# Layer 0 attention of a two-layer trunk: stacked halves, slabs spread over the head steps

## The chip, the cores and the metric

One core of one Trainium2 chip runs the whole program. The metric is device microseconds of one execution; the time before is the median of 3 runs. "Slab" is used below for the product of one 1024 x 128 block of weights with the 512 tokens of activations, which are kept transposed (features in partitions, tokens in columns).

## The reference

A decoder trunk of two layers on x (512 tokens x 1024), all float32. The change touches layer 0:

```python
proj = rmsnorm(x, norm_mix_e) @ w_in_e        # 1024 x 2312: qa ka va fa qb kb vb
log_f = log_sigmoid(fa + b_f); F = cumsum(log_f)          # one gate per A head
out_a = causal_attention(qa, ka, va, bias=F[t] - F[s])    # 8 heads of 64
out_b = window_attention(qb, kb, vb, sinks, rel_bias)     # 8 heads of 64, 2 kv heads, window 128
x = x + concat(out_a, out_b) @ w_out_e
x = x + square(relu(rmsnorm(x) @ w_mlp1)) @ w_mlp2
```

Layer 1 has a sparse attention (C) and a latent attention (D), an output projection and an MLP of the same size; a last norm follows.

## The kernel before

Every float32 operand of a large product is split into a high half, rounded to fp32r, and a low half, the rest. A product is then three matmuls (`product`, L573 to L575): high x high, low x high, high x low. ScalarE makes the high halves (`copy`, L954), GpSimd those low halves of weights (`split`, L1287) and VectorE those low halves of activations (`sub`, L1414).

Weights come in slabs through two buffers: SyncE loads slab n into `raw`, ScalarE rounds it into `wh` (`split_slab`), GpSimd subtracts into `wl`, TensorE runs 8 tiles x 3 matmuls of 512 columns into a PSUM bank (`slab`). Slab n+2 is split when slab n has been used. VectorE takes a finished slab out of its bank (`take_slab`, L1455: times the norm factor into `tbuf`), ScalarE rounds it to its place (`projected`), VectorE subtracts the low half (`projected`).

Layer 0 has 19 input slabs in the order of `slab_plan`: fa (8 columns wide), ka0 to ka3, qa0 to qa3, va0 to va3, kb, vb, qb0 to qb3. Slab n uses bank 4 + n % 4. Values (va, vb) are transposed on TensorE (`turn_values`). The gate (`forget_gate`) runs on VectorE and ScalarE after slab 0: exp, log, and a scan (L1540). All 19 slabs come first; the scores of heads 0 and 1 are put ahead of and behind the last of them. Then the heads follow (0 to 7 are A, 8 to 15 are B), in steps s that handle three heads at a time:

- TensorE (`heads`): `scores(s+2)`, `values(s)`, `turn_probs(s+1)`.
- VectorE: low halves of the transposed probabilities of s, `maxima(s+2)` (L1588), `normalise(s+1)` (L1607), low half of the output of s.
- ScalarE: high halves of the transposed probabilities of s, exponentials of s+2 (L1132), high half of the output of s.
- GpSimd: `prepare(s+3)`: the gate rows of an A head, or the low half of the bias strip of a B head.

Each engine takes its instructions in program order. The scores of an A head are, for each of 4 blocks of 128 queries (128, 384, 256 and 512 columns): one product of the gate rows (L691), three products of 64 rows for q and k (L573 to L575), and a bf16 mask (L694). Those of a B head are two products with the bias strip (L675, L676) and three of 64 rows. `turn_probs` (L742) transposes 10 blocks of probabilities of an A head into banks 3, 4 and 5, and 7 blocks of a B head into banks 3 and 4. `values` is three products for each of 4 key tiles, with all 128 columns of a pair of heads of which one half is used. The output projection (8 slabs, `out_projection`) reads `xh` and `xl`; it begins with 7 tiles of its first slab ahead of the values of the last head. The MLP follows.

The change and the steps of the prediction touch: `slab_plan`, `pj` (the bank of a slab), `pt_parts` and `pt_banks` (the banks of the transposed probabilities), `scores`, `turn_probs`, `values`, `out_projection`, `projected`, `forget_gate`, `heads`, `prepare`, and the loops of each engine that call them.

## Time and profile before

| | |
|---|---|
| median of 3 runs | 1320.89 us (1316.92 to 1330.01) |
| profiled execution, span from first to last instruction | 1328.7 us; it has no other time of its own |
| mean granted TensorE clock | 0.965 of 2.4 GHz |
| TensorE busy | 1278.8 us (96%), 5905 matmuls |
| VectorE, ScalarE, GpSimd busy | 703.6 (53%), 489.5 (37%), 511.8 us (39%) |
| chain that ended last | PE 83%, DVE 10%, ACT 3%, issue 2% |
| moved from HBM | 97.91 MB, 75 GB/s over the span |

How to read it: PE is TensorE, PEld its weight loads, DVE VectorE, ACT ScalarE, POOL GpSimd, SP SyncE. L573 is line 573 of the kernel before. Matmuls are pipelined, so the listed length of one (0.39 us for 512 columns) is longer than the distance to the next (0.227 us); lengths of stretches are taken from starts. The granted clock is a share of 2.4 GHz: 0.50 is the lower level. A line that belongs to a helper (L954, L1414) stands for many places; the tile names tell which.

### The profile page before, as it was taken

To read this page: it belongs to the slowest core of one execution; us is meant where nothing else is said; L and a number is where in the kernel's file an instruction comes from. 1 tells how busy PE (TensorE), PEld (TensorE's weight loads), DVE (VectorE), ACT (ScalarE), POOL (GpSimd) and SP (SyncE) were. 2 spreads that over 40 slices of the span, in tenths; PEclk is the share of its full clock that TensorE was granted. 3 is DMA by queue.
4 is the path that set the end of the run, shared out by engine and by line. 5 is a ranking of instruction groups with operands and counts; after the bars stand their busy time and mean duration, and the time that the engine had idled before them with its cause. 6 is when DMAs were issued, how large, how long until landed. Compare 5 with 4: busy or idle time off the path is not lost.

```text
span 1328.7 us, 16277 instructions
## 1 busy us (share of the span) xinstructions
PE 1278.8 (96%) x5905; PEld 1034.2 (78%) x5905; DVE 703.6 (53%) x1068; ACT 489.5 (37%) x884; POOL 511.8 (39%) x257
## 2 busy tenths in 40 slices
PE   6999899999999999999999899899999999999997
PEld 4788678787888888888777578677878888888886
DVE  5743576566426235155556889465664262351554
ACT  5423455433223223134334268453432232221332
POOL 1445321044444444445522355110444444444441
PEclk8999799999999999999879979799999999999998
DMA  5333000133333333333321100000333333333332
GB/s 147 82 95 92 19 17 17 41 98 93 95 95 96 97 97 104 97 95 95 79 64 48 48 17 25 17 25 1 97 93 95 95 96 97 100 103 95 95 95 79
DMA packets 188955, 100.84 MB, mean 76 GB/s; under 512 B 8710, under 2 KB 186161, under 8 KB 188898
## 3 DMA queue, kind: packets, MB, share of 16 engines
q1 hardware_dynamic: 188754, 100.02, 26.5%
q8 instruction: 35, 0.57, 0.2%
q14 instruction: 22, 0.18, 0.0%
q10 hardware_dynamic: 144, 0.07, 0.0%
HBM read 97.91 MB, written 2.16 MB: 75 GB/s over the span
## 4 chain that ended last, share of the span: by engine, by line
PE 83%; DVE 10%; ACT 3%; issue 2%; POOL 1%; DMA 1%; SPq 0%; ACTq 0%; DVEq 0%; POOLq 0%
PE bank L573 26%; PE bank L575 25%; PE bank L574 25%; PE bank L742 2%; DVE probs L1607 2%; DVE score L1666 2%; DVE best L1662 1%; DVE sqsum L1462 1%; ACT probs L1132 1%; PE bank L702 1%; DVE probT_l L1414 1%; PE bank L675 1%; PE bank L612 1%; PE bank L691 1%; DMA raw<-in_w_in_e 0%
## 5 line engine op out<-in xcount | busy, mean ns | idle before, releaser
L1287 POOL TENSOR_TENSOR wl<-raw,wh 128x1024 fp32r<-128x1024 f32 (+1 forms) x174 | 423.3, 2433 | 615.5 <-ACT wh L954 615.5
L573 PE MATMUL bank<-ur,wh 128*128 128x512 f32 x1024 | 399.3, 390 | 0.0
L574 PE MATMUL bank<-ur,wh 128*128 128x512 f32 x1024 | 398.4, 389 | 0.0
L575 PE MATMUL bank<-ur,wl 128*128 128x512 f32 x1024 | 398.4, 389 | 0.0
L954 ACT ACTIVATE wh<-raw 128x1024 fp32r<-128x1024 f32 (+1 forms) x174 | 183.7, 1056 | 581.0 <-PE bank L575 579.3
L574 PEld LDWEIGHTS bank<-ur,wh 128*128 128x128 f32 x1024 | 192.2, 188 | 40.5 <-issue 0.5
L573 PEld LDWEIGHTS bank<-ur,wh 128*128 128x128 f32 x1024 | 192.2, 188 | 40.4 <-issue 0.5
L575 PEld LDWEIGHTS bank<-ur,wl 128*128 128x128 f32 x1024 | 192.2, 188 | 39.7
L1561 DVE TENSOR_TENSOR xT<-bank,xT 128x512 f32<-128x512 f32 x64 | 44.2, 691 | 226.7 <-PE bank L575 226.7
L573 PE MATMUL bank<-xh,wh 128*128 128x512 f32 (+1 forms) x368 | 150.8, 410 | 7.9 <-DVE xl L1468 4.6
L1414 DVE TENSOR_TENSOR ur<-sq,ur 128x512 fp32r<-128x512 f32 x64 | 129.1, 2017 | 44.8 <-ACT ur L954 44.8
L574 PE MATMUL bank<-xl,wh 128*128 128x512 f32 (+1 forms) x368 | 147.0, 400 | 0.0
L575 PE MATMUL bank<-xh,wl 128*128 128x512 f32 (+1 forms) x368 | 146.9, 399 | 0.0
L573 PEld LDWEIGHTS bank<-xh,wh 128*128 128x128 f32 (+1 forms) x368 | 70.0, 190 | 29.9 <-issue 13.8
L1552 DVE TENSOR_TENSOR tbuf<-bank,rstd 128x512 f32<-128x512 f32 x64 | 44.2, 691 | 92.1 <-PE bank L575 91.7
L1132 ACT ACTIVATE probs<-bank,negmax 128x256 f32<-128x256 f32 (+5 forms) x128 | 63.8, 506 | 76.0 <-DVE negmax L1588 75.9
L575 PEld LDWEIGHTS bank<-xh,wl 128*128 128x128 f32 (+1 forms) x368 | 70.2, 191 | 16.8 <-issue 1.2
L574 PEld LDWEIGHTS bank<-xl,wh 128*128 128x128 f32 (+1 forms) x368 | 70.1, 190 | 15.9 <-issue 1.6
L1462 DVE TENSOR_TENSOR sqsum<-sqsum,sq 128x512 f32<-128x512 f32 x36 | 66.1, 1836 | 24.6 <-ACT sq L979 22.8
L1588 DVE TENSOR_REDUCE negmax<-bank 128x1 f32<-128x256 f32 (+5 forms) x128 | 55.2, 461 | 44.5 <-PE bank L575 28.1
L573 PE MATMUL bank<-ur 128*128 128x512 f32 (+10 forms) x116 | 52.5, 453 | 8.1 <-DVE tbuf L1656 5.2
L1414 DVE TENSOR_TENSOR probT_l<-bank,probT_h 128x512 fp32r<-128x512 f32 (+1 forms) x88 | 48.3, 598 | 16.0 <-ACT probT_h L954 15.6
(192 smaller groups left out, 1448.4 us busy)
## 6 DMA issues: line engine op xcount, KB each, us to landing
raw<-in_w_mlp SPq DMA_DIRECT2D x128, 512.0 KB, 3.9
raw<-in_w_in_e SPq DMA_DIRECT2D x18, 512.0 KB, 3.8
raw<-in_w_in_o SPq DMA_DIRECT2D x10, 512.0 KB, 3.8
raw<-in_w_out_e SPq DMA_DIRECT2D x8, 512.0 KB, 3.9
raw<-in_w_out_o SPq DMA_DIRECT2D x8, 512.0 KB, 3.8
strip_raw<-bias_rows SPq DMA_DIRECT2D x8, 256.0 KB, 3.1
out<-probs SPq DMA_DIRECT2D x4, 512.0 KB, 2.6
probs<-in_x SPq DMA_DIRECT2D x2, 512.0 KB, 4.5
```

Source lines behind the costliest of these rows:

```text
L573: mm(dst, lhs[0], rhs[0], start=start, stop=False, skip_group_check=not check)
L574: mm(dst, lhs[0], rhs[1], start=False, stop=False, skip_group_check=not check)
L575: return mm(dst, lhs[1], rhs[0], start=False, stop=stop, skip_group_check=not check)
L742: done = nc.tensor.transpose(dst, probs[:, slot, c:c + P], ident[:, :])
L954: return nc.scalar.activation(dst, src, ACT.Copy, scale=scale)
L1132: e = nc.scalar.activation(probs[:, slot, pc:pc + w], bank[b][:, col:col + w], ACT.Exp, bias=negmax[:, slot, blk:blk + 1], accum_out=expsu ...
L1287: return nc.gpsimd.tensor_tensor(dst, a, b, ALU.subtract)
L1414: return v.tensor_tensor(dst, a, f(b), ALU.subtract)
L1462: v.tensor_tensor(sqsum[:, :], sqsum[:, :], sq[:, m % 2, :], ALU.add).then_inc(sq_added, 1)
L1552: v.tensor_tensor(t, ps, rstd[:, :], ALU.mult).then_inc(slab_taken, 1)
L1561: v.tensor_tensor(xT[:, m, :], ps, xT[:, m, :], ALU.add).then_inc(slab_taken, 1)
L1588: m = v.reduce_max(negmax[:, j % 2, blk:blk + 1], bank[b][:, col:col + w], AX.X, negate=True)
```

## The change

Seven things in layer 0, and nothing in what is computed:

1. Stacked halves of q and k. For an A head, `q` holds the high half in 64 rows and the low half in the other 64, `k1` the high half of k twice; `q2` holds the high half of q beside the gate rows, `k2` the low half of k beside the gate's halves. The scores are two products of 128 rows in place of one of the gate and three of 64 rows. For a B head two products in place of three.
2. Stacked halves of v. `v` holds high and low as two column halves, so `first_values` makes two products in place of three and leaves two partial outputs in the two row halves of bank 6. ScalarE copies one (`output_half`), VectorE adds the other (`outputs_summed`), ScalarE rounds the sum (`output_hi`), GpSimd subtracts once per pair of heads (`output_lo`). The output projection reads these new tiles.
3. The order of slabs is by pairs of heads: ka0, qa0, fa, va0, ka1, qa1, va1, ka2, qa2, va2, ka3, qa3, va3, kb, qb0, vb, qb1, qb2, qb3. Five come first; the others are spread over the steps -2 to 11 (`SLABS_AT`).
4. fa is loaded as 8 columns and written 16 times side by side by the split, so its slab is 128 columns wide; the gate works on 64 rows. ka0, a whole slab, is the first.
5. Input slabs use banks 4 and 7 (n = 2 and 3: banks 5 and 6). A heads' transposes use bank 3, bank 5, and bank 3 again for the fourth part.
6. Each step begins with that fourth part (`last_part`, two transposes, steps 0 to 7), then the slab, then the scores of the head two ahead.
7. The first two output slabs are made in part in steps 12 to 15 (`OUT_TILES_AT`: 14 of their 16 tiles).

The diff, cut to its core:

```diff
+    def pair(i):
+        return [(f"ka{i}", 512 + P * i), (f"qa{i}", P * i), (f"va{i}", 1024 + P * i)]
+    even = pair(0)[:2] + [("fa", 1536)] + pair(0)[2:] + pair(1) + pair(2) + pair(3) \
+        + [("kb", 2056), ("qb0", 1544), ("vb", 2184)] + [(f"qb{i}", 1544 + P * i) for i in range(1, 4)]
...
+LEAD = 5
+SLABS_AT = {-2: (5,), -1: (6,), 0: (7,), 1: (8,), 2: (9, 10), 3: (11,), 4: (12, 13), 5: (14,), 6: (15,), 7: (16,), 9: (17,),
+            11: (18,)}
+V_LEFT_AT = {0: (6,), 7: (15,)}
+OUT_TILES_AT = {12: ((0, 0, 4),), 13: ((1, 0, 4),), 14: ((0, 4, 6), (1, 4, 6)), 15: ((0, 6, 7), (1, 6, 7))}
...
         def pj(n):
+            if n in (2, 3):
+                return bank[3 + n]
+            if n < N_OUT0:
+                return bank[7 if n % 2 else 4]
             return bank[4 + n % 4]
...
+            if attention(j) == "A":
+                return [(0, 3, 0, 0, 512), (1, 5, 0, 128, 384), (3, 5, 384, 384, 128), (2, 3, 0, 256, 256)]
...
@@ scores @@
-                            mm(dst, fl[:, qs], gf[:, slot, 0:width], start=True, stop=False)
-                            product(dst, (qa[0][r:r + 64, t, qs], qa[1][r:r + 64, t, qs]),
-                                    (ka[0][r:r + 64, t, 0:width], ka[1][r:r + 64, t, 0:width]), start=False, stop=False)
+                            mm(dst, own["q"][:, e, qs], own["k1"][:, e, 0:width], start=True, stop=False)
+                            mm(dst, own["q2"][:, e, qs], own["k2"][:, e, 0:width], start=False, stop=False)
                             last = mm(dst[:, P * blk:P * (blk + 1)], ident_b[:, :], causal[:, :], start=False, stop=True)
...
@@ TensorE @@
+            def first_values(j):
+                pe.wait_ge(p_lo, head_slabs(j)[1] + 1)
+                if j:
+                    pe.wait_ge(o_sum, j)
...
+                    mm(dst, vs, probT_h[:, pc:pc + nq], start=i == 0, stop=False, skip_group_check=not check)
+                    last = mm(dst, vs, probT_l[:, pc:pc + nq], start=False, stop=i == 3, skip_group_check=not check)
...
+            def first_step(s):
+                waiting = None
+                if 0 <= s < NH:
+                    turn_probs(s, last_part)
+                for n in V_LEFT_AT.get(s, ()):
+                    turn_own(n)
+                for n in SLABS_AT.get(s, ()):
+                    first_slab(n)
+                    if waiting is not None:
+                        turn_own(waiting)
+                    waiting = n if is_v(n) else None
+                if s + 2 < 2 * NH:
+                    scores(s + 2)
+                for part in OUT_TILES_AT.get(s, ()):
+                    first_out_tiles(*part)
+                if 0 <= s:
+                    first_values(s)
+                if 0 <= s + 1 < 2 * NH:
+                    turn_probs(s + 1, first_parts)
...
+            pe.wait_ge(att_lo, KT)
+            for i in range(2):
+                slab_tiles(N_OUT0 + i, [KT - 1], range(KT), att)
+            for n in range(N_OUT0 + 2, N_OUT0 + KT):
...
@@ ScalarE, projected @@
+                    if name[0] == "k":
+                        for d in range(2):
+                            for e in range(2):
+                                last = copy(own["k1"][HD * d:HD * (d + 1), e, :], t[HD * e:HD * (e + 1), :])
+                    else:
+                        for e in range(2):
+                            rows = slice(HD * e, HD * (e + 1))
+                            copy(own["q"][rows, e, :], t[rows, :])
+                            last = copy(own["q2"][HD:P, e, :], t[rows, :])
...
+            def first_step(s):
+                if NH <= s + 3 < 2 * NH:
+                    strip(s + 3)
+                if 0 <= s:
+                    probs_hi(s)
+                if 1 <= s:
+                    output_hi(s - 1)
+                for n in V_LEFT_AT.get(s, ()):
+                    projected(n, EVEN[n][0], n)
+                for n in SLABS_AT.get(s, ()):
+                    split_slab(n + 2)
+                if s + 2 < 2 * NH:
+                    exponentials(s + 2)
+                for n in SLABS_AT.get(s, ()):
+                    if n not in V_LEFT:
+                        projected(n, EVEN[n][0], n)
+                if 0 <= s:
+                    output_half(s)
+                if s == 2 * NH - 1:
+                    output_hi(s)
...
@@ ScalarE, the first slabs @@
             split_slab(3)
+            projected(0, EVEN[0][0], 0)
+            gate_function(0)
+            projected(1, EVEN[1][0], 1)
             split_slab(4)
+            gate_function(1)
+            split_slab(5)
+            gate_rounded()
             load_exp()
...
+            split_slab(6)
+            projected(3, EVEN[3][0], 3)
+            projected(4, EVEN[4][0], 4)
...
@@ VectorE @@
+            def first_step(s):
+                if 0 <= s:
+                    probs_lo(s)
+                if 0 <= s + 1 < 2 * NH:
+                    normalise(s + 1)
+                for n in V_LEFT_AT.get(s, ()):
+                    projected(n, EVEN[n][0], n)
+                for n in SLABS_AT.get(s, ()):
+                    take_slab(n, HD ** -0.5 if EVEN[n][0][0] == "q" else 1.0)
+                if s + 2 < 2 * NH:
+                    maxima(s + 2)
+                for n in SLABS_AT.get(s, ()):
+                    if n not in V_LEFT:
+                        projected(n, EVEN[n][0], n)
+                if 0 <= s:
+                    outputs_summed(s)
...
@@ GpSimd @@
+            for n in range(LEAD + 2):
+                split(n % 2, n)
+            prepare(0)
+            for s in FIRST_STEPS:
+                if s + 3 < 2 * NH:
+                    prepare(s + 3)
+                for n in SLABS_AT.get(s, ()):
+                    split(n % 2, n + 2)
+                if 2 <= s and s % 2 == 0:
+                    output_lo(s - 1)
```

`bank_left` makes the fourth part of an A head's transposes wait until the low half of the first part of the same head has been taken (`pt_lo`), since both use bank 3. `first_slab(n)` waits until slab n-2 has been taken. `projected` for kb makes four copies and four subtractions as before, for qb two and two, for va and vb one and one.

## Rows read from the trace of the kernel before

**Rows 1.** Busy times by stage: start:end, length, each engine's busy us (xcount), granted clock, DMA

```profile
16.20:140.20 124.00, 120.92 (x530) 91.98 (x530) 64.42 (x84) 49.47 (x81) 49.62 (x22) 0.98 0.30 82
140.20:157.40 17.20, 14.20 (x50) 11.30 (x51) 8.84 (x19) 6.16 (x16) 5.41 (x4) 0.50 0.11 31
157.40:253.00 95.60, 91.17 (x565) 72.96 (x563) 68.45 (x172) 55.29 (x165) 15.56 (x22) 1.00 0.05 12
253.00:298.70 45.70, 45.31 (x207) 37.43 (x205) 27.46 (x24) 16.97 (x24) 16.77 (x7) 1.00 0.33 99
```

**Rows 2.** TensorE's timeline, end of slab 18: start, us, engine, line, operation, out<-in, xcount, [idle before]

```profile
135.18 0.39 PE L573 MATMUL bank<-xh,wh 128*128 128x512 f32 x1
...
135.86 0.22 PE L691 MATMUL bank<-ur 128*128 128x128 f32 x1
...
143.20 2.37 PE L742 MATMUL bank<-fixed,probs 128*128 128x128 f32 x10 [3.17 <-DVE probs L1607]
```

**Rows 3.** TensorE's timeline, one step of an A head

```profile
172.34 1.31 PE L742 MATMUL bank<-fixed,probs 128*128 128x128 f32 x10 [0.61 <-DVE probs L1607]
173.41 0.31 PE L691 MATMUL bank<-ur 128*128 128x128 f32 x1
...
177.47 0.47 PE L573 MATMUL bank<-probT_h,ur 128*128 128x512 f32 x1
...
180.25 1.31 PE L742 MATMUL bank<-fixed,probs 128*128 128x128 f32 x10 [0.61 <-DVE probs L1607]
```

**Rows 4.** TensorE's timeline, one step of a B head

```profile
209.45 0.93 PE L742 MATMUL bank<-fixed,probs 128*128 128x128 f32 x7
...
215.92 0.98 PE L742 MATMUL bank<-fixed,probs 128*128 128x128 f32 x7 [0.17 <-DVE probs L1607]
```

**Rows 5.** TensorE's timeline, scores of a D head, first product to the one behind

```profile
784.04 0.23 PE L573 MATMUL bank<-ur 96*128 96x128 f32 x1
...
786.34 0.48 PE L573 MATMUL bank<-ur 128*128 128x512 f32 x1
```

**Rows 6.** ScalarE's timeline: weight split, copies of kb, exponentials, output copy

```profile
109.76 1.06 ACT L954 ACTIVATE wh<-raw 128x1024 fp32r<-128x1024 f32 x1 [4.38 <-PE bank L575]
110.72 2.54 ACT L954 ACTIVATE ur<-tbuf 64x512 fp32r<-64x512 f32 x4
...
176.41 0.37 ACT L1132 ACTIVATE probs<-bank,negmax 128x128 f32<-128x128 f32 x1 [1.50 <-DVE negmax L1588]
...
178.43 0.69 ACT L1132 ACTIVATE probs<-bank,negmax 128x512 f32<-128x512 f32 x1 [0.53 <-DVE negmax L1588]
...
179.67 0.59 ACT L954 ACTIVATE xh<-bank 64x512 fp32r<-64x512 f32 x1 [0.47 <-PE bank L575]
```

**Rows 7.** VectorE's timeline: scan of the gate, take, subtractions of kb, maxima, normalising

```profile
49.05 1.21 DVE L1540 TENSOR_TENSOR_SCAN rstd_q<-sq,tbuf 8x512 f32<-8x512 f32 x1
...
109.70 0.69 DVE L1455 SCALAR_TENSOR_TENSOR tbuf<-bank,rstd 128x512 f32<-128x512 f32 x1 [3.60 <-PE bank L575]
113.29 2.79 DVE L1414 TENSOR_TENSOR ur<-tbuf,ur 64x512 fp32r<-64x512 f32 x4 [2.90 <-ACT ur L954]
...
175.56 1.24 DVE L1588 TENSOR_REDUCE negmax<-bank 128x1 f32<-128x128 f32 x3 [0.28 <-PE bank L694]
...
178.51 1.69 DVE L1607 TENSOR_SCALAR probs<-probs,rsum 128x128 f32<-128x128 f32 x4
```

**Rows 8.** ScalarE's timeline, the start: split of slab 1, table of the Exp

```profile
12.08 1.06 ACT L954 ACTIVATE wh<-raw 128x1024 fp32r<-128x1024 f32 x1 [1.66 <-DMA raw<-in_w_in_e]
...
39.95 1.28 ACT L1041 ACT_TABLE_LOAD   x1 [0.20 <-DVE sq L1529]
```

**Rows 9.** The page's costliest groups: GpSimd's split (busy, mean ns | idle before)

```profile
L1287 POOL TENSOR_TENSOR wl<-raw,wh 128x1024 fp32r<-128x1024 f32 (+1 forms) x174 | 423.3, 2433 | 615.5 <-ACT wh L954 615.5
```

**Rows 10.** Busy times and granted clock of two stretches: the first products, and 832 to 850

```profile
16.20:20.70 4.50, 4.45 (x11) 1.42 (x12) 4.50 (x8) 4.19 (x8) 0.00 (x0) 0.50 0.44 117
...
832.00:850.00 18.00, 14.30 (x47) 10.29 (x46) 7.59 (x18) 7.25 (x22) 2.50 (x2) 0.63 0.05 15
```

More of the change, by code:

```diff
@@ L431, in normed @@
             return xn if norm[0:3] == "mlp" else (xh, xl)
-        def out_order(first):
-            return list(range(KT)) if first == 0 else [4, 5, 6, 7, 0, 1, 2, 3]
+        OUT_ORDER1 = [4, 5, 6, 7, 0, 1, 2, 3]
+        FIRST_STEPS = range(-2, 2 * NH)
         def head_steps(first, last):
-            return range(first - (4 if attention(first) == "D" else 3), last)
+            return range(first - 4, last)
         def latent(first, j):
@@ L801, in heads, with first_slab, turn_own, first_out_tiles @@
                         latent_key((s + 4) % NH)
-            def out_projection(n0, first, last):
-                order = out_order(first)
-                pe.wait_ge(o_lo, direct_before(last - 2))
-                if first:
-                    pe.wait_ge(o_pair_lo, NH // 2)
+            def first_slab(n, norm_part=None, after=KT - 1):
+                if n >= 4:
+                    pe.wait_ge(slab_taken, n - 1)
+                if n >= 6 and is_v(n - 2):
+                    pe.wait_ge(p_lo, n - 1)
+                slab(n, n % 2, pj(n)[:, :], (xh, xl), (lambda k: pe.wait_ge(xg_lo, k + 1)) if n == 0 else None,
+                     norm_part=norm_part, after=after)
+            def turn_own(n):
+                pe.wait_ge(slab_taken, n + 1)
+                for a in range(NQ):
+                    last = nc.tensor.transpose(pj(n)[:, P * a:P * (a + 1)], tbuf[:, n % 2, P * a:P * (a + 1)], ident[:, :])
+                last.then_inc(vt_ready, 1)
+            def first_out_tiles(i, k0, k1):
+                pe.wait_ge(slab_taken, N_OUT0 - 1 + i)
+                pe.wait_ge(att_lo, k1)
+                slab_tiles(N_OUT0 + i, range(k0, k1), range(KT), att)
+            def first_parts(kind):
+                return range(3 if kind == "A" else 4)
+            def last_part(kind):
+                return [3]
+            def first_step(s):
[17 more added lines that the diff above has]
+                    turn_probs(s + 1, first_parts)
+            def out_projection(n0, last):
+                order = OUT_ORDER1
+                pe.wait_ge(o_lo, c_before(last - 2))
+                pe.wait_ge(o_pair_lo, NH // 2)
                 slab_tiles(n0, order[:-1], order)
@@ L1101, in factors_of_sums, with probs_hi, exponentials @@
                     copy(diag[slot][:, P * blk:P * (blk + 1)], ident, rsum[:, slot, blk:blk + 1]).then_inc(diag_made, 1)
+            def probs_hi(s):
+                for k, (b, c0, w) in enumerate(pt_banks(s)):
+                    act.wait_ge(pt_ready, pt_before(s) + k + 1)
+                    if k == 0 and s:
+                        act.wait_ge(o_ready, s)
+                    copy(probT_h[:, 512 * k:512 * k + w], bank[b][:, c0:c0 + w]).then_inc(pt_hi, 1)
+            def exponentials(j):
+                slot = j % 2
+                if j >= 2:
+                    act.wait_ge(pt_ready, pt_before(j - 1))
+                us = units(j)
+                for i, (blk, b, col, w, pc) in enumerate(us):
+                    act.wait_ge(max_ready, 3 * j + b + 1)
+                    e = nc.scalar.activation(probs[:, slot, pc:pc + w], bank[b][:, col:col + w], ACT.Exp,
+                                             bias=negmax[:, slot, blk:blk + 1],
+                                             accum_out=expsum[:, slot, blk:blk + 1])
+                    if i + 1 == len(us) or us[i + 1][1] != b:
+                        e.then_inc(exp_done, 1)
@@ new lines, in output_half, with output_hi @@
+            def output_half(s):
+                r = out_tile(s)[1]
+                if s >= 4 and s % 2 == 0:
+                    act.wait_ge(att_lo, s // 2 - 1)
+                act.wait_ge(o_ready, s + 1)
+                copy(o_f32(s)[r:r + HD, :], bank[6][0:HD, :]).then_inc(o_half, 1)
+            def output_hi(s):
+                tile, r = out_tile(s)
+                act.wait_ge(o_sum, s + 1)
+                copy(att(0, tile)[r:r + HD, :], o_f32(s)[r:r + HD, :]).then_inc(o_hi, 1)
+            def first_step(s):
[18 more added lines that the diff above has]
+                    output_hi(s)
@@ L1109, in heads @@
                     if first <= s:
-                        for k, (b, w) in enumerate(pt_banks(s)):
-                            act.wait_ge(pt_ready, pt_before(s) + k + 1)
-                            if k == 0 and s:
-                                act.wait_ge(o_ready, s)
-                            copy(probT_h[:, PT_COL[b]:PT_COL[b] + w], bank[b][:, 0:w]).then_inc(pt_hi, 1)
+                        probs_hi(s)
                     if latent(first, s + 3):
@@ L1124, in heads @@
                     if first <= s + 2 < last:
[L1125 to L1136 removed]
+                        exponentials(s + 2)
                     if first <= s:
```

445 lines of the change are left out of this document (240 added, 205 removed).

## The prediction

> **What bounds the kernel now.** I read the busy times by stage first [rows 1]. From 16.2 to 140.2 us, the input slabs, TensorE is busy 120.9 of 124 us at the full clock. In the attention of layer 0 it is busy 91.2 of 95.6 us from 157.4 to 253.0; before that lie 17.2 us at a granted clock of 0.50. The output projection is 45.3 of 45.7 us. So TensorE bounds every stage that the change touches, while VectorE has work for 68.5 and ScalarE for 55.3 of the 95.6 us. Then TensorE's timeline. The three products of a tile of slab 18 take 135.86 - 135.18 = 0.68 us, 0.227 each, 0.443 ns a column, so a slab of 8 tiles 5.45 us; a wait for the normalised probabilities ends at 143.20 [rows 2]. A step of an A head lasts 180.25 - 172.34 = 7.9 us, of which 1.07 are transposes, 4.06 scores, and the values start at 177.47 [rows 3]. A step of a B head lasts 215.92 - 209.45 = 6.5 us [rows 4].
>
> **What it takes off TensorE.** Stacked halves fill all 128 rows. A scores need two wide products per block in place of four, with widths 128, 384, 256 and 512. The nearest row is a D head, three wide products and the same mask with no switch between 64 and 128 rows: 784.04 to 786.34 = 2.3 us [rows 5]. One product fewer is 1280 columns x 0.443 ns = 0.57, so 1.7 us (bounds: 1.25 by columns alone, 2.7 if the products now in use keep half of their 4.06). Values drop from three products to two: 2 x 1280 x 0.443 + 0.1 = 1.3 us, from 2.0. New A step: 1.07 + 1.7 + 1.3 = 4.1, saved 3.8. B: 18 products of at most 258 columns at 0.115 = 2.0 for scores, 8 x 0.115 = 0.9 for values, 7 transposes 0.7: 3.6, saved 2.9. Over 8 + 8 heads TensorE loses 30 + 23 = 53 us of work. If the slabs hid the rest, that would be the gain.
>
> **What it puts in front of TensorE.** Bank 4 now belongs to the slabs, so an A head's fourth part of transposes goes back into bank 3. It stands at the head of the next step, in front of the slab, and waits until ScalarE has rounded and VectorE has subtracted the first bank of the same head. Both queues are in order, and both have, ahead of that, the projection of the slab just taken. Take T as the end of a slab. ScalarE: split of the next weights from T+0.2 to 1.3 (1.06); exponentials of head s+2 once VectorE has the maxima of bank 0, T+1.8 to 4.0 (two groups of 1.4 and 0.8: 176.41 to 177.8, 178.43 to 179.2); four copies of 64x512 for k or q, 2.54, to 6.5; the half output 0.6, to 7.1; then the rounding of the transposes 0.6, to 7.7 [rows 6]. VectorE: take 0.69; maxima 1.24 for three groups and 0.69 for the 512 columns, as the take, to T+2.9; two subtractions (half of the four in 2.79), 6.6 to 8.0; the sum of the output halves 0.69 to 8.6; the first low part 0.69 to 9.25 [rows 7]. TensorE itself is ready for that transpose at T + 1.7 + 1.3 + 0.85 = 3.85. It stands 5.4 us. With two transposes 0.25 and the slab 5.45 the period of a k or q step is 9.55 + 5.45 = 15.0 us; slab plus old step were 5.45 + 7.9 = 13.35. The saved 3.8 turn into a wait, and 1.6 more are lost.
>
> **The sum, at full clock.** Start: slab 0 was 8 columns wide and is now a whole one, 480 KB more ahead of slab 1, whose split already waited 1.66 us for its load at 12.08 [rows 8]. Between 0 and 2.4 us; I take 1.3. Slab 0 begins at 17.6, slab 3 and the bias products end at 46.3. The gate now comes third, and ScalarE puts four copies (2.5), the Exp with its table (1.28 + 0.63), four copies and a split (1.06) in one line from 40.0, so POOL's split of slab 4 (2.43 each [rows 9]) is ready at 50.5: TensorE waits 4.2. The scan that ended the gate at 50.26 [rows 7] ends near 56, behind POOL's splits. Then come rounding, Exp table, bias copies and split 6 to 60.5, POOL's split and preparation (2.43 + 1.57) to 64.5, scores 1.7, slab 6, and the first chain as above (exponentials, four copies, two subtractions, normalising 1.69, maxima, exponentials, the first bank): slab 7 ends at 86.9. It would have ended near 67.6 before; the 19 us hold two heads' scores.
> From there, slab end to slab end: 15.0 (slab 8); 20.45 (9 and 10); 16.05 (11; a value copy and its transposes more); 20.45 (12 and 13); 17.4 (14; four subtractions for kb); 13.75 (15; two copies less); 12.45 (16; the chain has no projection in it). B heads have no such transpose. Their steps 7/8 and 9/10 hold one slab for two heads: values of head 8 wait for the projection of qb1, the half output and the low parts, T+8.3; then values 0.9, normalising ends 9.5, transposes to 10.3, slab 5.45: 15.8, twice. Sum 147.2, so slab 18 ends at 234.1. The scores of head 14 wait for qb3, T+6.4; with the 14 output tiles (12 products, 2.7 us, in three steps and half in the last), values and transposes, the last values end at T+26.3. The half copied, summed, rounded and split on POOL (0.6 + 0.7 + 0.6 + 1.3 and the hops) make 3.5: T+29.8 = 263.9. 50 tiles of 0.68 are 34.1. Both output slabs end together, so slab 21 waits for its split: 0.2 + 1.06 + 2.43 - 0.68 = 3.0. The MLP starts at 301.0, against 298.7: **+2.3 us** where the work fell by 53.
>
> **The clock.** The wait of 3.17 us before 143.20 lies in 17.2 us at 0.50, one of the two levels, 1.2 GHz against 2.4 [rows 1, 2]; from 832 to 850 TensorE stood 18.0 - 14.3 = 3.7 us and had 0.63. Dense products at the start took 4.5 us at 0.50 until the level rose [rows 10]. A wait of 5.4 us before each slab should bring the low level each time, and 4.3 us of the slab then run at half rate: 2.1 us each, for slabs 7, 8, 9, 11, 12, 14, 15 (14.7), and 2.0 after the two waits at the end: **+16.7 us**. Bounds: 0, and 3.4 per slab if the low level outlasts the slab partly (+26). I take the value nearest to the start's row. Slab 4's loss is hidden by the gate.
> The Trainium skill, "TensorE: Matmul & The Clock Gate", section "HAM oscillation", says that bursts of matmuls with waits in between pay the re-throttling anew at each burst. By that rule the term is the 16.7 us; without it, 0. Row and rule agree for single waits; no run here shows a repeated one.
>
> **Total.** +2.3 + 16.7 = +19.0 us. The profiled execution has a span of 1328.7 us, inside the three runs (1316.92 to 1330.01, median 1320.89); I add the difference to the median: **1339.9 us**.
>
> **Rivals.** (1) *The clock stays up*: the slab between two waits is dense enough. For: the short waits from 157.4 to 253.0, 4.4 us over 16 steps, left it at 1.00 [rows 1]. Against: the two long ones [rows 1, 10]. 1320.9 + 2.3 = 1323.2. (2) *The chain is shorter*: copies and subtractions overlap or meet less, so that TensorE stands under 3.2 us, the shortest wait here that came with a low clock. Then 8 steps win 2.2 us each and nothing is lost to the clock: 1323.2 - 17.6 = 1305.6. For: some ten hops of 0.05 to 0.1 are in my chain. Against: every member has a row, and the order is the program's. (3) *Other side: the slabs hide everything*. TensorE stays the bound as it is now. 46.3 + 15 slabs 81.8 + value transposes 2.2 + A 32.8 + B 28.8 + output 43.6 + the waits at the end 6.5 = 242, which is 56.7 less than 298.7: 1264. It decides if the first low part of a head is ready within 3.85 us of the slab's end; the copies alone end at T+6.5, so it needs that part to pass the projection in both queues. For: ScalarE and VectorE have only 8 to 9 us of work each in a period of 10. Against: the order. (4) *It does less than it says*, the scores still switch rows: 1 us more per A step on TensorE lies inside its wait, so nothing changes in A steps; in B steps up to +8.
>
> **How the numbers follow.** Forecast 0.56, rival 1 0.22, rival 2 0.12, rival 3 0.10 (4 widens the forecast). A measurement of this kernel tells about 1% (13 us) from no change. Slower by over 1%: most of the forecast, 0.53, and 0.01 of rival 1. Within 1%: 0.03 + 0.20 + 0.03 = 0.26. Faster: 0.01 + 0.09 + 0.10 = 0.20. Range: below, past rival 2, 1302; above, the upper clock bound (+9) and 1 us more per A step from POOL's holding up of VectorE (+8): 1357.
>
> **What would show it.** Right: TensorE's first transposes of steps 0 to 7 wait some 5 us each for the low part; slab ends 15 us apart; the granted clock falls to 0.50 between the slabs; the attention stage has TensorE busy under 75%; the last wait before the output tile is about 3.5 us and slab 21 waits 3 for POOL. A scores take 1.7 us. Wrong: waits under 3 us there (rival 2), a clock of 1.00 throughout (rival 1), TensorE over 95% busy up to a MLP start near 242 us (rival 3).

## The result, and the profile after

The changed kernel takes 1350.49 us (median of 4 runs, 1349.42 to 1353.75), against 1320.41 us for the kernel before in the same comparison: a ratio of 1.0217, with a 95% interval of 1.0167 to 1.0268. It is slower, by 30.1 us in the medians where 19.0 were forecast; 1350.5 lies inside the range. The times of the kernel before alone fall into two groups, 1317 to 1321 and 1330 to 1334 us (twelve and thirteen of 25 runs in one comparison), so its median was 1330.11, 1320.76 or 1319.35 us in the comparisons below, and a ratio within 1% of 1 says little by itself.

The page's first part, each engine's busy time with its share of the span:

```profile
PE 1244.4 (92%) x5740; PEld 1012.7 (75%) x5745; DVE 702.7 (52%) x1079; ACT 513.0 (38%) x925; POOL 515.5 (38%) x261
```

TensorE is at 92% over the whole span, and this hides what happened in layer 0. Read where it waits. The waits of layer 0 in the changed kernel (engine, operation, line, what it waited for: us in total, times, longest):

```profile
PE bank L815 <- DVE probT_l L1616: 39.4, 8, 7.7
PE bank L746 <- issue: 7.7, 3, 2.7
PE bank L639 <- DVE xl L1670: 6.2, 1, 6.2
PE bank L639 <- POOL wl L1475: 5.9, 2, 3.4
...
PE bank L639 <- POOL ur L1475: 3.4, 1, 3.4
```

The first row is the eight fourth parts of the transposes, each waiting for the low part: 4.9 us on average, 39.4 in all. The second, "issue", is three waits in front of the scores of heads 10, 12 and 14, which need the projection of a query slab that has just ended. The third, 6.2 us, is the start of the kernel: the first slab waits for its activations. The fourth holds slab 4 (3.4) and slab 21 (2.5), the fifth the last tile of the attention's output.

One whole step of an A head shows the chain. TensorE's timeline (start, us, engine, line, operation, out<-in, xcount, [idle before]); slab 7 ends where the first scores begin:

```profile
88.22 0.22 PE L760 MATMUL bank<-ur 128*128 128x128 f32 x1
...
89.87 0.48 PE L850 MATMUL bank<-probT_h,ur 128*128 128x512 f32 x1
...
91.23 1.04 PE L815 MATMUL bank<-fixed,probs 128*128 128x128 f32 x8
97.64 0.66 PE L815 MATMUL bank<-fixed,probs 128*128 128x128 f32 x2 [5.38 <-DVE probT_l L1616]
```

ScalarE's timeline of the same step:

```profile
88.48 1.06 ACT L1081 ACTIVATE wh<-raw 128x1024 fp32r<-128x1024 f32 x1 [5.61 <-PE bank L641]
90.06 0.37 ACT L1265 ACTIVATE probs<-bank,negmax 128x128 f32<-128x128 f32 x1 [0.52 <-DVE negmax L1801]
...
92.09 2.55 ACT L1081 ACTIVATE ur<-tbuf 64x512 fp32r<-64x512 f32 x4
94.66 0.59 ACT L1081 ACTIVATE sq<-bank 64x512 f32<-64x512 f32 x1
95.15 1.06 ACT L1081 ACTIVATE probT_h<-bank 128x512 fp32r<-128x512 f32 x2
```

and VectorE's:

```profile
94.67 1.39 DVE L1616 TENSOR_TENSOR ur<-tbuf,ur 64x512 fp32r<-64x512 f32 x2 [3.77 <-ACT ur L1081]
96.08 0.69 DVE L1840 TENSOR_TENSOR sq<-bank,sq 64x512 f32<-64x512 f32 x1
96.81 1.29 DVE L1616 TENSOR_TENSOR probT_l<-bank,probT_h 128x512 fp32r<-128x512 f32 x2
```

Read them together from T = 88.22. The exponentials and the read-outs behind them end at T+3.9, the four projection copies at T+6.4, the half output at T+7.0, the rounding of the first bank (half of the 1.06) near T+7.5. VectorE subtracts for the projection until T+7.8, adds the halves until T+8.6, and its first low part is ready at T+9.2. TensorE had nothing to do from T+4.04 on, so it stood 5.38 us. Each of these times lies within some 0.2 us of the prediction's.

What the stages became (start:end, length, each engine's busy us, granted clock, DMA): up to slab 7; up to slab 16; up to slab 18; to the wait for the last output tile; the output slabs. They answer to [rows 1].

```profile
17.30:88.20 70.90, 60.45 (x248) 46.76 (x249) 47.94 (x77) 39.55 (x72) 20.91 (x11) 0.87 0.23 61
88.20:210.90 122.70, 86.58 (x421) 71.22 (x420) 53.63 (x110) 56.41 (x127) 31.14 (x22) 0.84 0.17 44
210.90:253.10 42.20, 36.79 (x206) 32.95 (x205) 24.43 (x61) 21.92 (x60) 11.38 (x12) 0.89 0.16 38
253.10:285.10 32.00, 25.72 (x166) 23.09 (x164) 18.67 (x43) 17.69 (x46) 7.37 (x6) 0.94 0.15 48
285.10:325.70 40.60, 38.13 (x151) 30.25 (x152) 24.44 (x20) 15.35 (x21) 17.16 (x7) 0.92 0.32 88
```

From 88.2 to 210.9 TensorE is busy 71% of the time, at a clock of 0.84. VectorE (44%) and ScalarE (46%) are busy less than half of it: no engine is the bound there; the order of the queues is.

One landmark serves all comparisons below: the product that sums the squares behind the output projection, in the kernel before and in the changed one (rows of the two timelines):

```profile
303.16 1.05 PE L612 MATMUL bank<-ones,sqsum 128*128 128x1 f32 x8 [0.85 <-DVE sqsum L1462]
```

```profile
330.12 1.05 PE L678 MATMUL bank<-ones,sqsum 128*128 128x1 f32 x8 [0.77 <-DVE sqsum L1664]
```

Up to here, in what the change touches, 27.0 us were lost. There is one profile of each kernel, and stretches ahead of every edit differ by up to some 2 us between them: slab 4 of the changed order began between 50.0 and 52.3 us. Where such a start matters below, it is taken off. From here to the end of the span the kernel before took 1328.7 - 303.2 = 1025.5 us and the changed one 1347.6 - 330.1 = 1017.5. The section on the hardware comes back to these 8 us; because of them the two spans differ by only 18.9. The profiled execution of before was the slowest of its four runs, so the medians differ by 30.1.

### The profile page after: what moved, and what is told of

It is laid out like the page before. It is cut to its first block, busy times and chain, and to the rows that moved or that the text cites. A ratio compares the mean times of both kernels' runs of the same rounds, so it can differ in the third digit from the quotient of the medians.

```text
span 1347.6 us, 16051 instructions
## 1 busy us (share of the span) xinstructions
PE 1244.4 (92%) x5740; PEld 1012.7 (75%) x5745; DVE 702.7 (52%) x1079; ACT 513.0 (38%) x925; POOL 515.5 (38%) x261
## 4 chain that ended last, share of the span: by engine, by line
PE 78%; DVE 11%; ACT 5%; issue 3%; POOL 1%; DMA 1%; SPq 0%; ACTq 0%; DVEq 0%; POOLq 0%
PE bank L639 24%; PE bank L641 24%; PE bank L640 23%; ACT probs L1265 2%; ACT ur L1081 2%; DVE score L1908 2%; PE bank L815 2%; DVE best L1904 1%; DVE probs L1820 1%; DVE probT_l L1616 1%; DVE ur L1616 1%; DVE sqsum L1664 1%; DVE negmax L1801 1%; PE bank L770 1%; POOL wl L1475 1%
## 5 line engine op out<-in xcount | busy, mean ns | idle before, releaser
L1475 POOL TENSOR_TENSOR wl<-raw,wh 128x1024 fp32r<-128x1024 f32 x174 | 426.2, 2450 | 668.8 <-ACT wh L1081 668.8
L639 PE MATMUL bank<-ur,wh 128*128 128x512 f32 x1088 | 428.8, 394 | 5.9 <-POOL ur L1475 3.4
L640 PE MATMUL bank<-ur,wh 128*128 128x512 f32 x1088 | 426.0, 392 | 0.0
L1081 ACT ACTIVATE wh<-raw 128x1024 fp32r<-128x1024 f32 x174 | 184.5, 1061 | 598.2 <-PE bank L641 595.7
L639 PE MATMUL bank<-xh,wh 128*128 128x512 f32 x304 | 131.4, 432 | 11.1 <-DVE xl L1670 6.2
L640 PE MATMUL bank<-xl,wh 128*128 128x512 f32 x304 | 126.0, 415 | 0.0
L641 PE MATMUL bank<-xh,wl 128*128 128x512 f32 x304 | 125.4, 413 | 0.0
L639 PEld LDWEIGHTS bank<-xh,wh 128*128 128x128 f32 x304 | 62.6, 206 | 28.9 <-issue 16.2
L641 PEld LDWEIGHTS bank<-xh,wl 128*128 128x128 f32 x304 | 61.6, 203 | 14.3
L640 PEld LDWEIGHTS bank<-xl,wh 128*128 128x128 f32 x304 | 62.2, 205 | 13.4 <-issue 0.7
L815 PE MATMUL bank<-fixed,probs 128*128 128x128 f32 x216 | 32.5, 292 | 42.9 <-DVE probT_l L1616 39.4
L1081 ACT ACTIVATE ur<-sq 128x512 fp32r<-128x512 f32 (+1 forms) x80 | 50.5, 631 | 40.2 <-DVE sq L1769 38.1
L1801 DVE TENSOR_REDUCE negmax<-bank 128x1 f32<-128x256 f32 (+5 forms) x128 | 52.0, 456 | 22.6 <-PE bank L641 18.9
```

The costliest lines, as they stand in the source:

```text
L639: mm(dst, lhs[0], rhs[0], start=start, stop=False, skip_group_check=not check)
L640: mm(dst, lhs[0], rhs[1], start=False, stop=False, skip_group_check=not check)
L641: return mm(dst, lhs[1], rhs[0], start=False, stop=stop, skip_group_check=not check)
L815: done = nc.tensor.transpose(dst, probs[:, slot, c:c + P], ident[:, :])
L1081: return nc.scalar.activation(dst, src, ACT.Copy, scale=scale)
L1475: return nc.gpsimd.tensor_tensor(dst, a, b, ALU.subtract)
```

## The experiments

All are compared with the kernel before, run beside them on the same chip. "Landmark" is the time of the product above in the profile; the time of a run can differ from it by the up to 11 us that the code behind it varies.

### 1. The transposes behind the slab

```diff
-                if 0 <= s < NH:
-                    turn_probs(s, last_part)
 ...
-                for n in SLABS_AT.get(s, ()):
+                for i, n in enumerate(SLABS_AT.get(s, ())):
                     first_slab(n)
+                    if i == 0 and 0 <= s < NH:
+                        turn_probs(s, last_part)
```

> The fourth part of an A head's transposes stands behind the first slab of the step, not ahead of it; nothing else. Theory (TensorE stands because this transpose waits for a low part that is queued behind the projection): the slab of 5.45 us now runs during that wait, the slabs stay at the full clock, but the third low part, the normalising and the maxima now follow the slab, so VectorE's chain gives a period near 12 us where 16.5 were measured: 8 steps x 3 to 4.5 us, 1317 to 1327 us. Rival (the waits are only the sign of too much work on VectorE and ScalarE): the wait moves behind the slab in full, period still 15 or more, 1340 to 1352 us.

Measured: 1320.47 us, ratio 0.9937 (0.9896 to 0.9978), landmark 288.56. The eight waits for the low part fell from 39.4 to 5.8 us:

```profile
PE bank L815 <- DVE probT_l L1616: 5.8, 5, 2.5
...
PE bank L746 <- DVE ur L1616: 4.2, 1, 4.2
```

Moving one call behind the slab takes 41.6 us out of layer 0 (330.12 to 288.56), of which 33.6 are waits of this kind. The median fell by 30.0 (1350.49 to 1320.47), less than the landmark: the code behind it took 3.4 us more in this profile, and the profiled run was the shortest of ten. So the place of the fourth part is the cause of the loss. With it gone the landmark comes 14.6 us before that of the kernel before; the ratio, with its whole interval under 1, points the same way.

### 2. The projection out of the way instead

The fourth part stays in front of the slab; ScalarE and VectorE process the projection of each slab one step later, in front of the next one's.

```diff
+LEFT_AT = {0: (6,), 1: (7,), 2: (8,), 3: (10,), 4: (11,), 5: (13,), 6: (14,), 7: (15,)}
+LEFT = (6, 7, 8, 10, 11, 13, 14, 15)
 ...
-                    if n not in V_LEFT:
+                    if n not in LEFT:
                         projected(n, EVEN[n][0], n)
```

> ScalarE and VectorE project the k, q and kb slabs (and qb0) one step later, behind the transposed probabilities and the normalising; TensorE's order is the changed kernel's. Theory: 2.54 us of copies and 1.4 us of subtractions leave the chain from the slab's end to the transpose, so it waits 2.3 us instead of 5.3 in the steps that projected (six of them, kb's 7.7 too): about 20 us less, and at least half of the low clock goes as well, 8 us: 1318 to 1330 us. Rival (the order of the queues does not matter, the sum of the work does): no change, 1345 to 1353 us.

Measured: 1336.35 us, ratio 1.0079 (1.0035 to 1.0122), landmark 308.59. TensorE's waits and one row of its timeline, with the scores behind the slab:

```profile
PE bank L817 <- DVE probT_l L1618: 19.8, 8, 3.1
```

```profile
95.42 0.41 PE L817 MATMUL bank<-fixed,probs 128*128 128x128 f32 x2 [2.00 <-DVE probT_l L1618]
...
102.84 0.22 PE L762 MATMUL bank<-ur 128*128 128x128 f32 x1
```

The waits are what the chain without a projection gives, but the time missed its window by 6 us, and the second row says why: from the transposes (0.25) to the scores the slab took 7.2 us in place of 5.45. A wait of 2.0 us still brought the low clock. I had counted on it to stay away below 3.2 us, the shortest wait of the kernel before that came with it [rows 2]. That bound was misread; the section on why the prediction was right shows the rows.

### 3. Both edits

> Both edits of e1 and e2. Theory: TensorE stands less than 1.5 us per step, periods of 10 to 11 us, the clock stays up: 1292 to 1308 us. Rival (VectorE is full at a period of 12): no better than the better of the two alone.

Measured: 1327.98 us, ratio 1.0003 (0.9958 to 1.0048), landmark 298.36. A miss. Steps 0 to 4 ran as expected (no wait over 1.3 us), and step 5 began 2.5 us earlier than in experiment 1. Then, in TensorE's timeline:

```profile
165.47 0.66 PE L817 MATMUL bank<-fixed,probs 128*128 128x128 f32 x2 [4.98 <-DVE probT_l L1618]
...
170.01 0.34 PE L748 MATMUL bank<-strip_h,flip_r 128*128 128x2 f32 x1 [3.89 <-issue]
```

VectorE's timeline has this in front of the maxima of step 5:

```profile
154.54 4.89 DVE L1618 TENSOR_TENSOR ur<-tbuf,ur 64x512 fp32r<-64x512 f32 x4 [1.15 <-ACT ur L1083]
```

These are the four subtractions for kb. They took 4.89 us here and 2.79 in the kernel before [rows 7]; why they were slower was not tried. The maxima, the exponentials and then the rounding of step 6 queue behind them, and the transposes wait 4.98 us. The projection of qb0 comes in step 6, when the scores of head 8 already want it (3.89). Leaving a projection for a step thus cost nothing up to step 4 and some 9 us at these two.

### 4. Filler before the waiting transposes

18 products of 512 columns that nobody reads stand in front of the fourth parts, so that TensorE works where it had stood; no data comes earlier.

```diff
                 if 0 <= s < NH:
 ...
+                    for _ in range(18):
+                        mm(pj(n)[:, :], wh[:, n % 2, 0:P], xh[:, 0, :], start=True, stop=True)
                     turn_probs(s, last_part)
```

> In steps 0 to 7, ahead of the waiting transposes, 18 extra products of 512 columns (4.1 us at full clock) into the bank of the slab that follows, which overwrites them: work added, nothing taken away. Theory of the clock (a wait of 5 us brings the low level, some 2.1 us lost in each slab): TensorE is busy in the waits, the end of each wait is unchanged, the slabs run at the full clock, 13 to 17 us less: 1333 to 1338 us. Rival (the low clock costs nothing since the queues set the pace): 1350 us. If the waits were shorter than 4.1 us of filler: slower, 1360 us or more.

Measured: 1348.09 us, ratio 1.0153 (1.0068 to 1.0238); in the profiled run landmark 319.16, 11.0 us earlier than without the filler. Its timeline of the second step, and the granted clock from 88 to 260 us against that of the changed kernel:

```profile
92.13 4.37 PE L929 MATMUL bank<-xh,wh 128*128 128x512 f32 x18
97.75 0.41 PE L815 MATMUL bank<-fixed,probs 128*128 128x128 f32 x2 [1.26 <-DVE probT_l L1623]
97.99 0.47 PE L639 MATMUL bank<-xh,wh 128*128 128x512 f32 x1
...
103.51 0.22 PE L760 MATMUL bank<-ur 128*128 128x128 f32 x1
```

```profile
88.10:260.00 171.90, 155.32 (x853) 131.96 (x851) 89.09 (x198) 88.46 (x214) 47.38 (x38) 0.97 0.15 41
```

```profile
88.20:253.10 164.90, 123.38 (x625) 104.16 (x624) 78.06 (x171) 78.32 (x186) 42.52 (x34) 0.86 0.16 42
```

The slab behind the wait takes 103.51 - 97.99 = 5.5 us where it took 6.8 (97.96 to 104.74). Useless work makes layer 0 shorter by 11.0 us, so the clock's share of the loss is real, and somewhat under the 14.7 predicted (slab 4, ahead of the edit, began 0.3 us earlier). The median shows only 2.4 of it: the profiled run was the shortest of five (1338.39), the others took 1347.9 to 1349.5 at a mean clock of 0.964 to 0.967 against 0.977. The landmark, not the median, sizes this effect.

### 5. and 6. The B heads' query slabs one step earlier

```diff
-SLABS_AT = {..., 6: (15,), 7: (16,), 9: (17,), 11: (18,)}
-V_LEFT_AT = {0: (6,), 7: (15,)}
+SLABS_AT = {..., 6: (15, 16), 8: (17,), 10: (18,)}
+V_LEFT_AT = {0: (6,)}
```

Experiment 5 is this edit alone; experiment 6 adds that of experiment 1 (in step 7, which has no slab now, the fourth part follows the scores).

> The changed kernel with the second slab of step 7 (queries of heads 10 and 11) moved into step 6, and those of heads 12/13 and 14/15 from steps 9 and 11 to 8 and 10, so that a slab no longer ends just before the scores that need its projection. Theory (these waits are part of what the prediction left out): TensorE's waits of 2.31, 2.71 and 2.71 us before the scores of heads 10, 12 and 14 go, 7.7 us, and with them part of the low clock around them, 2 to 4 us; step 6 gets a second slab, whose projection lengthens the wait of step 7 by up to 2. 1350 - 10 = 1340 us, ratio to the kernel before 1.014 (1.009 to 1.018). Rival (the B steps are bound by ScalarE's and VectorE's chain whatever the scores wait for): the waits come back before the values and transposes, 1348, ratio 1.020.

> Both edits: the fourth part of the transposes behind the first slab of its step (in step 7, which has none, behind the scores), and the query slabs one step earlier. Theory: the first edit alone gave a ratio of 0.9937, with waits of 4.25, 2.71 and 2.71 us left before scores of B heads. 9.7 us go, at most 2 come back in step 7, and 2 to 4 of the clock: 1320 - 11 = 1309 us, ratio 0.985 (0.980 to 0.990): this would beat both kernels. Rival: the B steps are bound by the chain anyway, 1318, ratio 0.992.

Measured: experiment 5, 1352.19 us, ratio 1.0232 (1.0196 to 1.0269), landmark 327.35; experiment 6, 1311.59 us, ratio 0.9933 (0.9899 to 0.9968), landmark 288.18, against 288.56 without the edit. By their times the rival stands in both. The traces say how much there was. From the second slab of step 4 to the last values the changed kernel took 126.0 us (154.62 to 280.60) and experiment 5 took 123.7 (154.68 to 278.33); experiment 1 took 103.2 (136.39 to 239.55) and experiment 6 took 100.0 (138.54 to 238.55). So the edit wins 2 to 3 us, not 10. The waits in front of the scores are gone, and in experiment 5 the waits of the second of these rows took their place:

```profile
PE bank L815 <- DVE probT_l L1616: 41.0, 8, 7.7
...
PE bank L850 <- DVE probT_l L1616: 4.3, 2, 2.2
```

Values now wait for their low part (L850) twice, 2.1 us each. In the steps of two B heads with one slab between them TensorE has about 12.6 us of work (two steps of 3.6 and a slab), and slabs 17 and 18 now begin 16.0 us apart (224.50 and 240.51): the chain over ScalarE and VectorE takes longer, whichever of its products TensorE stands in front of.

### 7. The kernel before with fewer products

Here the old order is untouched, and the result leaves out the low parts that these products carry: two of the four products of an A head's scores, one of three of a B head's, one of three of each value product in layer 0.

```diff
-                            product(dst, (qa[0][r:r + 64, t, qs], qa[1][r:r + 64, t, qs]),
-                                    (ka[0][r:r + 64, t, 0:width], ka[1][r:r + 64, t, 0:width]), start=False, stop=False)
+                            mm(dst, qa[0][r:r + 64, t, qs], ka[0][r:r + 64, t, 0:width], start=False, stop=False)
```

> The kernel before, its order untouched, with the products left out that the change saves: two of the four of an A head's scores, one of the three of a B head's scores and of every value product in layer 0 (low parts are left out of the result). TensorE's work falls by 16 to 53 us less what the switches between row halves keep. Theory (the change lost its gain in the order of the steps, not in the products): in the old order, with no slab between the heads, the steps of 7.9 and 6.5 us fall until ScalarE and VectorE bound them, at 4.3 us of VectorE work a step and some waits about 5.2: 8 x 2.7 + 8 x 1.3 = 32 us less, ratio 0.976 (0.962 to 0.985). Rival (the chain of a head is the bound at the old period already): under 8 us less, ratio over 0.994. A third case, that many short waits bring the low clock, would show as 0.50 in the stage and give back up to half of the 32.

Measured: 1313.62 us, ratio 0.9930 (0.9899 to 0.9960), landmark 294.94 against 303.16. Only 8.2 us, and 1.7 of them lie ahead of every product that was left out (the last slab ended at 134.2 in place of 135.9): this is on the rival's side. TensorE's timeline shows A steps of 6.25 us in place of 7.9 [rows 3], with a wait in each:

```profile
176.26 1.31 PE L741 MATMUL bank<-fixed,probs 128*128 128x128 f32 x10 [1.27 <-DVE probs L1611]
...
182.51 1.31 PE L741 MATMUL bank<-fixed,probs 128*128 128x128 f32 x10 [0.84 <-DVE probs L1611]
```

and two stretches, 173.4 to 195 with A steps and the one behind them:

```profile
173.40:195.00 21.60, 18.54 (x106) 13.87 (x105) 18.13 (x46) 14.76 (x47) 3.62 (x7) 1.00 0.11 26
...
220.00:236.00 16.00, 16.00 (x81) 13.87 (x80) 10.38 (x27) 9.48 (x27) 1.59 (x3) 0.74 0.00 0
```

So a step of an A head is bound by its chain at 6.3 us: TensorE waits for the normalised probabilities in each, and VectorE is busy 18.1 of 21.6 us, 5.2 us of a step where I had counted 4.3. Part of what is won goes to a lower clock. In the old order shorter products alone could not have given the 53 us of products that the change saves. My theory that it would have given 32 of them was wrong.

### 8. Filler before the B heads' scores

```diff
+                if s + 2 in (10, 12, 14):
+                    n = head_slabs(s + 2)[0]
 ...
+                    for _ in range(8):
+                        mm(pj(n)[:, :], wh[:, (n + 1) % 2, 0:P], xh[:, 0, :], start=True, stop=True)
                 if s + 2 < 2 * NH:
                     scores(s + 2)
```

> The changed kernel with 8 products of 512 columns, 1.8 us at full clock, that nobody reads, between the taking of a query slab and the scores that wait for its projection, for heads 10, 12 and 14: the waits of 2.31, 2.71 and 2.71 us shrink to about 1 each and nothing is computed earlier. Theory (the term that the prediction left out is the clock that these waits cost: slab 17 took 2 us too long, the stretch at 236 to 252 us had 0.79, that at 260 to 268 also): the granted clock stays at 1.00 there, the sum of squares after layer 0's attention moves from 330.1 to about 323 us, the time to 1344. Rival (the B steps fall to the low clock through something else, as the kernel before with fewer products did at 220 to 236 us with no wait over 0.3 us): it stays at 329 to 331, the time at 1350.

Measured: 1356.93 us, ratio 1.0264 (1.0223 to 1.0305), landmark 328.91. By the time a miss, by the stage half a hit. The stretches around the scores of heads 12 and 14, in the changed kernel and with the filler:

```profile
236.00:248.00 12.00, 9.29 (x54) 9.04 (x53) 7.63 (x18) 8.47 (x27) 4.83 (x6) 0.72 0.20 57
...
256.00:264.00 8.00, 5.29 (x32) 4.79 (x31) 5.62 (x13) 4.71 (x14) 3.34 (x4) 0.82 0.01 3
```

```profile
236.00:248.00 12.00, 10.77 (x80) 9.81 (x79) 8.53 (x22) 6.75 (x18) 4.96 (x5) 1.00 0.17 48
...
256.00:264.00 8.00, 7.13 (x46) 6.17 (x46) 5.47 (x13) 4.88 (x13) 3.59 (x4) 1.00 0.00 1
```

The clock stays at 1.00 there, and from the start of slab 16 to the landmark 115.2 us pass in place of 119.2 (210.95 to 330.12, and 213.73 to 328.91): 4.0 us belonged to the clock around these waits, and all of it around two of the three. From slab 16 to slab 17, around the scores of head 10, both take 17.6 us; there the clock was at 1.00 without the filler. From slab 17 to slab 18 it is 16.5 in place of 19.0, and from slab 18 to the two output tiles ahead of the last values (277.85, and 279.13 without the filler) 30.0 in place of 31.6. Experiments 2 and 4, which have the old code in this place, took 18.9 and 18.8, and 31.6 and 31.5, so this is more than the noise of one profile. The profiled execution had by then lost 2.8 us in steps that the edit does not touch, and it took 1355.5 - 328.9 = 1026.6 us behind the landmark where the changed kernel took 1017.5. The median therefore does not measure the edit.

### 9. Experiment 6 with the A heads' projections one step later

```diff
+LEFT_AT = {0: (6,), 1: (7,), 2: (8,), 3: (10,), 4: (11,)}
+LEFT = (6, 7, 8, 10, 11)
```

> The version with turns behind the slab and queries one step earlier, and in addition the projections of the A heads' slabs 7, 8, 10 and 11 one step later on ScalarE and VectorE (those of kb and qb0 stay, since their delay cost 9 us of waits in the earlier run with all of them). Theory: of TensorE's waits the 2.45 us of step 1 and 0.5 of each two-slab step go, and the clock stays up there: the sum of squares comes at 284 in place of 288 us, the time at 1308, ratio 0.991 (0.987 to 0.996). Rival (the projections of slabs 11 and 12 meet in step 4 and hold kb's up): the gain is lost in step 5, no difference to the version without.

Measured: 1308.78 us (1306.35 to 1316.82, 9 runs), ratio 0.9911 (0.9873 to 0.9948), landmark 285.03. The time is the one expected and the lowest median of all versions: 0.9% below the kernel before, and 41.7 us below the changed one (medians of two comparisons). It is not told apart from experiment 6, whose interval of the ratio overlaps. The traces say that the theory was half right. Of the 3.15 us between the landmarks 2.3 were there before the edit begins (slab 4 began at 50.02 in place of 52.32). The waits went, and slab 10 began 5.6 us earlier (104.45 in place of 110.04), 3.3 of it by the edit; but most of that was lost again in the steps of the B heads, where slabs 17 and 18 took 6.0 us each in place of 5.6:

```profile
178.00:184.00 6.00, 5.40 (x23) 4.51 (x22) 3.86 (x12) 4.33 (x13) 0.74 (x1) 0.72 0.29 86
...
190.00:198.00 8.00, 5.77 (x37) 5.31 (x36) 5.59 (x14) 5.33 (x16) 2.45 (x5) 0.81 0.27 77
```

In experiment 6 the same stretches (183 to 189 and 195 to 203) had 1.00. So the edit by itself is worth about 1 us. TensorE still waits 6.0 us for transposes and 4.2 for values.

## Why the prediction was right, and where its size was off

**The stall before the slab** was right in place and size. Predicted: 5.4 us in a k or q step, A scores 1.7, values 1.3, a period of 15.0 and 2.1 more for the clock. Measured: 5.38, 1.65, 1.36, and 16.5 for the step of slab 8 (88.22 to 104.74). The next three intervals were forecast, with the clock, at 22.55, 18.15 and 22.55; they were 22.15, 18.12 and 22.5. Experiments 1 and 2 show both halves of the reason: past the slab, or with no projection in the chain, the waits shrink from 39.4 to 5.8 and 19.8 us in all.

**The start** was nearly right: slab 4 began at 50.57 (50.5 predicted) after a wait of 3.4 (4.2), and slab 7 ended at 88.2, where 86.9 and 2.1 for the clock were forecast.

**The clock term** was right in kind. The Trainium skill, "TensorE: Matmul & The Clock Gate", section "HAM oscillation", says that bursts with waits between them pay the low clock at each burst; the changed kernel's trace agrees, with 0.84 from 88 to 211 us. Experiment 4 puts a number on it: 11.0 us, of 14.7 predicted for those slabs. The slabs themselves say the same: they took 0.8 to 2.0 us longer each than slabs at the full clock in the kernel before (5.57 us one, 11.02 two in a row), 10.5 in all.

**The mis-sized term** is again the clock, in the steps and waits where I had put down none of it. At the landmark 27.0 us were lost and 19.0 forecast. The slab ends place the difference. Slab 15 ended at 202.8, 1.9 us ahead of the forecast with the clock in it (86.9 + 7 x 2.1 + the intervals up to it = 204.7), no interval off by more than 0.6. That this came out so well is in part luck: the clock term was some 4 us too large there, and the chain some 2 too short, for experiment 4, with the clock at 1.00, ended slab 15 at 192.4, where the forecast without the clock has 190.0. Slab 16 then came after 14.8 us where 12.45 were forecast, slab 17 after 16.5 (15.8), slab 18 after 19.0 (15.8): the forecast is passed by 4.4. The stretch from slab 18 to the MLP took 72.6 us (253.1 to 325.7), where 66.9 and 2.0 for the clock were forecast, 3.7 more. The waits there are of 2.3 to 3.4 us. The prediction said "B heads have no such transpose" and let them run at the full clock, though it had their waits for the query projections in its own sum. Experiment 8 gives 4.0 us of this to the clock around two of these waits. At slab 16 the wait was 2.58 us and the slab took 6.7, but 5.55 in experiment 4, which fills that wait: 1.1 us. In front of it 0.7 us went to the four transposes of vb (210.24 to 210.95), which the prediction's words for that interval do not name. The rest, behind slab 18 above all, was not tried by itself.

**A bound was misread** in the kernel before: that a wait of 3.2 us was the shortest that came with the low clock. Its own trace has shorter ones. TensorE's timeline and two stretches behind these waits:

```profile
655.92 1.87 PE L612 MATMUL bank<-ones,sqsum 128*128 128x1 f32 x8 [2.50 <-DVE sqsum L1462]
...
680.79 0.38 PE L573 MATMUL bank<-ur 32*128 32x256 f32 x1 [1.04 <-DVE ur L1414]
```

```profile
655.90:662.00 6.10, 6.08 (x18) 5.18 (x19) 1.70 (x9) 0.28 (x2) 0.00 (x0) 0.50 0.20 60
...
684.00:703.00 19.00, 19.00 (x48) 13.15 (x47) 6.13 (x11) 4.42 (x9) 0.00 (x0) 0.50 0.11 28
```

Waits of 2.50 and 1.04 us were followed by the level of 0.50, the second by 19 us of it with TensorE busy throughout. So the bound of rival 2 could have been refuted before any run, and the waits of 2 to 3 us in the B heads' steps would then have had a price.

**Rival 1** (the clock stays up) is refuted by the 0.84. **Rival 2** (the chain is shorter, and waits under 3.2 us leave the clock alone) is refuted twice: the waits were 5.4, and experiment 2, which made them 2 to 2.7, still had slow slabs. **Rival 3** (the slabs hide everything, MLP start at 242) is not reached even where TensorE no longer needs the low part so early: with the transposes behind the slab the landmark is 288.6, 14.6 us before the old kernel's, where rival 3 had 56.7. Experiment 7 shows in the old order what is missing, the chain of a head over ScalarE and VectorE, which then bounds the steps; experiment 5 points to the same in the new one. I had given TensorE's sum as the only bound of that case. **Rival 4** is out: A scores took 1.65 us and B scores 2.1 (202.82 to 204.92), where 1.7 and 2.0 were forecast.

## What to carry to other kernels

When two queues are in order, look at what stands first in a step: an instruction that waits for the end of a long chain belongs behind the independent work, and moving one such call here was worth 41.6 us in its stage. Work taken from the busiest engine is a gain only down to the next bound; work out the period of the chain over the other engines first (6.3 us a step in experiment 7, where TensorE had about 5 of work; the changed kernel's step has 4.1). And before setting the wait from which the clock is priced, look up every stretch of the low level in the trace, not the longest waits alone.

## What the runs showed of the hardware

**Short waits came with the lower clock too, and not every time.** In the kernel before, waits of 2.50 and even 1.04 us were followed by the low level (the rows above). It came with a wait of 2.0 us in experiment 2 (a slab of 7.2 us behind it) and of 2.7 in the changed kernel (0.72 at 236 to 248 us). But a wait of 2.31 us at 224.24 in the changed kernel left it at 1.00 from 223 to 239, and one of 1.3 left the slab at 5.5 (experiment 4). In experiment 7 the clock was 0.74 over 16 us in which TensorE had no wait at all; what preceded were steps of 6.1 us with waits of 0.3 to 0.6 each. The length of the last wait alone does not decide; more than that these runs do not show.

**Code that no edit touched varied by 10.6 us between profiles.** From the landmark to the end, the eleven profiles of this study took between 1017.4 us (experiment 4) and 1028.0 (experiment 6). The same 120 us of layer 1, counted from the landmark, in the profile of before and of the changed kernel:

```profile
743.20:863.20 120.00, 108.08 (x568) 86.31 (x566) 92.57 (x222) 67.94 (x183) 50.36 (x38) 0.86 0.08 25
```

```profile
770.10:890.10 120.00, 106.54 (x596) 84.80 (x598) 93.44 (x226) 73.79 (x202) 51.62 (x39) 0.93 0.09 25
```

The granted clock is 0.86 in one and 0.93 in the other, which gets 596 products done in place of 568. So a stage is better compared by a landmark in its own trace, and a time by its median over many runs. The stage in front of the landmark varies too, though less: in experiment 8 it had lost 2.8 us by slab 16, in steps that the edit does not touch.
